# Polynomial of the scan's steps on GpSimd, function table loaded ahead of x, and norm sums at the second tile of both up stages

## The edit

The polynomial leaves VectorE's queue for GpSimd's, ahead of the masks, with a new semaphore `poly_new` on which VectorE waits before it puts the exponent back. GpSimd has the fused multiply-subtract of the two reduction steps as two instructions. SyncE loads the gains first, then the first part of x, then `lam`. ScalarE gets one small copy ahead of its first wait for data. In both up stages the one-column matmuls go from k = 10 of the first tile to k = 1 of the second, the wide one from k = 6 to k = 13 of the second; the root and the diagonal go behind the low half and the sum of the first output tile.

```diff
@@ sync
-            sp.dma_start(lam[:, :, :], t["lam"]).then_inc(s5_in, 16)
             sp.dma_start(par[:, 0:KT], t["par"][:, 0:KT]).then_inc(gains_in, 16)
...
             load_x(0)
+            sp.dma_start(lam[:, :, :], t["lam"]).then_inc(s5_in, 16)
@@ gpsimd, between the memsets of steps and of masks
+            LN2 = (0.693359375, -2.12194440e-4)
+            MAGIC = 1.5 * 2.0 ** 23
+            g.wait_ge(s5_in, 16)
+            chain(G.tensor_scalar(z(0), lam[:, 2, :], -87.3, 88.0, MAX, MIN))
+            chain(G.tensor_scalar(z(1), z(0), 1.0 / math.log(2.0), MAGIC, MUL, ADD))
+            chain(G.tensor_scalar(z(1), z(1), MAGIC, None, SUB))
+            for part in LN2:
+                chain(G.tensor_scalar(z(12), z(1), -part, None, MUL))
+                chain(G.tensor_tensor(z(0), z(0), z(12), ADD))
+            chain(G.tensor_scalar(z(2), z(0), 1.0 / 8, 1.0, MUL, ADD))
+            for k in range(7, 0, -1):
+                chain(G.tensor_tensor(z(2), z(2), z(0), MUL))
+                ins = G.tensor_scalar(z(2), z(2), 1.0 / k, 1.0, MUL, ADD)
+                if k > 1:
+                    chain(ins)
+                else:
+                    ins.then_inc(poly_new, 1)
@@ scalar
+            a.wait_ge(consts_ready, 1)
+            A.activation(sqt_root[:, 0:1], ones[:, 0:1], ACT.Copy)
             a.wait_ge(gains_in, 16)
             x_high(0)
@@ scalar, ffn
                 act_split(a, b_up + LEAD, 4, 0, range(1, 2))
-                act_norm(a, n)
                 act_split(a, b_up + LEAD, 4, 0, range(2, 3))
...
                     low_half(a, q_up, b_up + 2 + 4 * i)
+                    if isinstance(i, int) and i == 0:
+                        act_norm(a, n)
                     act_split(a, b_up + LEAD + 3, 4, i, range(0, 1))
@@ vector
-            v.wait_ge(s5_in, 16)
-            chain(V.tensor_scalar(z(0), lam[:, 2, :], -87.3, 88.0, MAX, MIN))
...
-            for part in LN2:
-                chain(V.scalar_tensor_tensor(z(0), z(1), -part, z(0), MUL, ADD))
...
+            v.wait_ge(poly_new, 1)
             chain(V.tensor_scalar(z(3).bitcast(i32), z(1), 127.0, None, ADD))
@@ vector, ffn
                 dve_split(v, b_up + LEAD, 4, 0, range(1, 2))
-                dve_diag(v, chain, n)
                 dve_split(v, b_up + LEAD, 4, 0, range(2, 3))
...
                     whole(i, 0)
                     if isinstance(i, int) and i == 0:
+                        dve_diag(v, chain, n)
                         dve_split(v, b_up + LEAD + 3, 4, i, range(0, 1))
@@ tensor, ffn
-                    if k == 10:
-                        pe_norm(p, n)
                 def second_rows(k):
-                    if k == 6:
+                    if k == 1:
+                        pe_norm(p, n)
+                    if k == 13:
                         pe_norm_wide(p, n)
```

More of the change, by code:

```diff
@@ L256, in hybrid_encoder @@
         xh_new, xl_new = sem("xh_new"), sem("xl_new")
+        poly_new = sem("poly_new")
         gains_in, gl_new, qk_scaled, sum_scaled = sem("gains_in"), sem("gl_new"), sem("qk_scaled"), sem("sum_scaled")
@@ L1227, in _ @@
             chain = Chain(v, dve_chain)
-            LN2 = (0.693359375, -2.12194440e-4)
-            v.wait_ge(s5_in, 16)
-            chain(V.tensor_scalar(z(0), lam[:, 2, :], -87.3, 88.0, MAX, MIN))
-            chain(V.tensor_scalar(z(1), z(0), 1.0 / math.log(2.0), MAGIC, MUL, ADD))
-            chain(V.tensor_scalar(z(1), z(1), MAGIC, None, SUB))
-            for part in LN2:
-                chain(V.scalar_tensor_tensor(z(0), z(1), -part, z(0), MUL, ADD))
[L1237 to L1240, removed]
             def x_low(k0, k1):
@@ L1982, in first_rows, with second_rows @@
                         p.wait_ge(xl_new, KT + layer * KT + {0: 4, 4: 8, 8: 12, 12: 14, 14: 15, 15: 16}[k])
-                    if k == 10:
+                def second_rows(k):
+                    if k == 1:
                         pe_norm(p, n)
-                def second_rows(k):
-                    if k == 6:
+                    if k == 13:
                         pe_norm_wide(p, n)
```

## The computation

```
for layer in (0, 1):
    u = rmsnorm(h, norm_mix[layer])
    h = h + (mLSTM and gated linear attention if layer == 0 else S5)(u)
    h = h + conv_ffn(rmsnorm(h, norm_ffn[layer]))      # up, causal conv of 3, silu * , down
return rmsnorm(h, norm_final)

rmsnorm(x, g) = x * rsqrt(mean(x * x) + EPS) * g
S5: dt = exp(log_dt); lam_bar = exp(lam * dt); b_bar = (lam_bar - 1) / lam * b
    x[t] = lam_bar * x[t-1] + b_bar u[t];  y = Re(c x) + d u; gelu; gated by sigmoid(y @ w_glu + b_glu)
```

## The kernel as it stood

| | us |
|---|---|
| median of 3 runs | 2108.86 |
| lowest and highest | 2106.55, 2109.66 |
| the profiled execution | 2109.98 |
| its span | 2108.3 |
| TensorE busy | 2047.2 (97%) |
| VectorE busy | 1595.7 (76%) |
| ScalarE busy | 1117.2 (53%) |
| GpSimd busy | 581.9 (28%) |

### One profiled run, no edit

The page is one execution under the profiler, slowest core; times in us unless marked ns, Lnnn a source line. Parts: engine busy times, 40 slices in busy tenths (PEclk is TensorE's granted clock), DMA queues, the critical chain, the costliest instruction groups (busy, mean ns, idle before and its releaser), DMA issues.

```text
span 2108.3 us, 40551 instructions
## 1 busy us (share of the span) xinstructions
PE 2047.2 (97%) x13014; PEld 1779.9 (84%) x13014; DVE 1595.7 (76%) x2231; ACT 1117.2 (53%) x1612; POOL 581.9 (28%) x686
## 2 busy tenths in 40 slices
PE   7999999999999999999999878999999999999997
PEld 6878877888888888888888777888888888888886
DVE  8876656888788888878888776888888888865554
ACT  5554345456666666654555314566566666644443
POOL 7996000970000000029776473300000000001110
PEclk9999999999999999999999889999999999999999
DMA  6455433556666555557887884555555555566664
GB/s 230 159 179 162 140 120 110 189 181 208 213 211 209 189 189 186 188 171 233 233 229 230 273 231 144 179 189 189 189 189 189 188 187 189 185 184 189 187 192 131
DMA packets 147452, 398.82 MB, mean 189 GB/s; under 512 B 23344, under 2 KB 48560, under 8 KB 147392
## 3 DMA queue, kind: packets, MB, share of 16 engines
q1 hardware_dynamic: 126464, 379.17, 56.4%
q10 hardware_dynamic: 20928, 18.88, 2.8%
HBM read 377.02 MB, written 18.87 MB: 188 GB/s over the span
## 4 chain that ended last, share of the span: by engine, by line
PE 84%; POOL 6%; DVE 5%; issue 2%; DMA 1%; ACT 1%; ACTq 0%; DVEq 0%; SPq 0%; POOLq 0%
PE bank L338 47%; PE bank L337 24%; PE bank L334 3%; DVE lo L316 2%; PE bank L335 1%; PE bank L1819 1%; PE bank L1821 1%; PE bank L1820 1%; PE bank L1848 1%; POOL nt L623 1%; DMA uu<-yg 1%; POOL nt L627 1%; POOL nt L625 1%; PE bank L2066 1%; POOL nt L636 0%
## 5 line engine op out<-in xcount | busy, mean ns | idle before, releaser
L316 DVE TENSOR_TENSOR lo<-raw,hi 128x1024 fp32r<-128x1024 f32 x698 | 898.2, 1293 | 192.2 <-ACT hi L309 178.4
L309 ACT ACTIVATE hi<-raw 128x1024 fp32r<-128x1024 f32 x698 | 733.9, 1057 | 399.0 <-PE bank L338 340.4
L338 PE MATMUL bank<-aa,hi 128*128 128x512 f32 x2588 | 907.0, 393 | 0.0
L338 PE MATMUL bank<-xx,hi 128*128 128x512 f32 x2236 | 785.2, 393 | 0.0
L337 PE MATMUL bank<-aa,lo 128*128 128x256 f32 x2588 | 724.9, 280 | 0.1
L337 PE MATMUL bank<-xx,lo 128*128 128x256 f32 x2236 | 626.8, 280 | 0.0
L338 PEld LDWEIGHTS bank<-aa,hi 128*128 128x128 f32 x2588 | 486.3, 188 | 102.5
L338 PEld LDWEIGHTS bank<-xx,hi 128*128 128x128 f32 x2236 | 420.3, 188 | 87.8
L337 PEld LDWEIGHTS bank<-aa,lo 128*128 128x128 f32 x2588 | 487.7, 188 | 6.4 <-DVE lo L316 0.4
L337 PEld LDWEIGHTS bank<-xx,lo 128*128 128x128 f32 x2236 | 421.8, 189 | 6.6 <-issue 0.4
L347 ACT ACTIVATE lowt<-bank 128x256 f32<-128x256 f32 x212 | 81.2, 383 | 238.7 <-PE bank L338 234.0
(11 more groups left out here) (341 smaller groups left out, 1906.5 us busy)
## 6 DMA issues: line engine op xcount, KB each, us to landing
raw<-in_up SPq DMA_DIRECT2D x344, 512.0 KB, 3.2
raw<-in_down SPq DMA_DIRECT2D x160, 448.0 KB, 3.5
raw<-in_w_in SPq DMA_DIRECT2D x98, 512.0 KB, 4.0
raw<-in_w_out SPq DMA_DIRECT2D x32, 512.0 KB, 3.8
raw<-in_down SPq DMA_DIRECT2D x32, 512.0 KB, 4.1
raw<-in_glu SPq DMA_DIRECT2D x32, 512.0 KB, 3.3
s_c<-cp ACTq DMA_DIRECT2D x16, 256.0 KB, 4.9
s_p<-ut ACTq DMA_DIRECT2D x32, 128.0 KB, 5.4
```

Source lines behind the costliest of these rows:

```text
L309: A.activation(hi[:, s, :], raw[:, s, :], ACT.Copy).then_inc(hi_done, 1)
L316: V.tensor_tensor(lo[:, s, :], raw[:, s, :], hi[:, s, :].bitcast(f32), SUB).then_inc(lo_done, 1)
L338: last = TE.matmul(bank[:, :], hi[:, s, w], x2(k)[:, :, :], start=False, stop=k == total - 1)
```

## Measured

New time over old: 1.0025, so close to no change.

The changed kernel is slower by a little: median 2113.85 us (2109.63 to 2115.91, 8 runs) against 2108.75 for the kernel before (2105.88 to 2109.66, 8 runs). The ratio is 1.0025, 95% interval 1.0016 to 1.0033, so 3.4 to 7.0 us. The forecast was 2111.4; the measured median lies inside the range, on the slow side. The profiled execution took 2113.71 (span 2111.8), 3.5 more in span than the one before.

A forecast was written before the change was run, and what follows sets the result against it. TensorE is busy 97% of the span, but GpSimd's finish sets the first stage's end. Against the profiled 2109.98: + 3.5 + 0.5 + 0.4 - 1.9 = + 2.5, 2112.5; expected median 2111.4, range 2104.5 to 2118.

The forecast's parts named there:

- GpSimd is where all work meets: First stage: GpSimd's finish at 125.87 sets when VectorE, ScalarE and TensorE go on; the change would make it 3.5 us later.
- masks and a small memset 9.5 us, as before: GpSimd's queue behind the polynomial: masks and memset keep their old duration, now running from 17.3 to 26.8.
- The other terms of the start: GpSimd before its chain: polynomial starts at 5.6 and takes 11.7 us, eight `rtmp` sums take 6.8; chain begins at 33.6.
- 32 to 36: Sign that the forecast is right: GpSimd's 128x64 memset falls at 32 to 36, with the idle time before it gone.
- The end: End of GpSimd's chain: about 13 operations left when VectorE falls idle at 123.4, 6.0 us at 0.47 each, ending at 129.4.
- first rival: GpSimd gets through faster, spared long waits beside VectorE, so the head start arrives: minus 4.2, median 2104.7; chance 0.13.
- VectorE's gain: VectorE's stream at the start: 2.7 us earlier, bounds 1.2 and 4.0, so idle from 123.4 instead of 126.14.
- The clock behind the stall: TensorE after its longer first-stage stall: 0.5 us more lost at the slow clock, between nothing and 1.65.
- First up stage: Moved norm matmuls, first up stage: a new wait of 0.63 at k = 15, 0.4 us lost, bounds 0 and 0.7.
- Second up stage: Moved norm matmuls, second up stage: 0.36 of shorter wait plus 1.55 of clock, 1.9 us gained, bounds 0 and 1.9.
- I take it that the clock stays up: Second up stage: TensorE's granted clock stays at 1.00 behind the shorter pause, worth 1.55 us.
- third rival: Second up stage: the clock drops in spite of the shorter pause, giving plus 4.4, median 2113.3; chance 0.12.

The follow-up runs named there:

- early exponents alone: Changed kernel with GpSimd's first two exponents issued behind the fourth of eight doublings instead of the sixth; 2107.41 us, ratio to the kernel before 0.9993.
- the kernel before with early exponents: Kernel before with one edit, GpSimd's first two exponents behind the fourth doubling instead of the sixth; 2107.51 us, ratio 1.0000.
- The masks late: Changed kernel with mask levels 3 to 6 and the `rtmp` sums put behind GpSimd's chain; 2107.39 us, ratio to the kernel before 0.9993.
- the head edits alone: Changed kernel with its up-stage edits undone, leaving the polynomial on GpSimd, table load and load order; 2115.64 us, ratio to the kernel before 1.0035.

## Afterwards

### Why the prediction was right, point by point

- **GpSimd is where all work meets.** Right for the change: TensorE's delay at 136.81 is 4.35, GpSimd's at its exponents 4.36, and early exponents alone took 6.4 us off. VectorE's time in hand was less secure than I wrote, as the kernel before with early exponents showed.
- **The step that failed: "masks and a small memset 9.5 us, as before".** They took 15.9 (18.64 to 34.52), and 14.2 in the second profile of the same kernel. Moved behind the polynomial they ran beside VectorE's stream of `lo` and other sums of two tensors, and selects that had taken 0.29 to 0.90 took up to 1.54 (1.62 in the second profile). I had charged that stream to the polynomial and the `rtmp` sums and forgotten the masks between them. The masks late, the sums with them, moved the chain's start from 37.47 to 24.05.
- **The other terms of the start.** First operation 5.80 (forecast 5.6); polynomial 12.8 (11.7: four operations were held, one for each `lo`, where I had counted two), 11.8 in the second profile; `rtmp` 2.9 (6.8: the price from dense stretches was too high), 5.1 in the second profile. Together the chain started 3.9 later than forecast, at 37.47, outside the 32 to 36 that I had named as a sign. That the sums took back 3.9 of the 6.4 us by which the masks were too cheap was luck.
- **The end.** 14 operations were left when VectorE fell idle, at 0.46 each (forecast 13 at 0.47), so the chain ended at 130.2 and not 129.4. By the forecast's own method a start 3.9 later leaves 17 (13 and 3.9 by 0.85, less 0.4 us of a later VectorE), 8.0 us; the same operations of the chain before that took 86.2 instead of 88.6, as the 5.81 of before did not come again and the longest was 3.25. That is the first rival's mechanism at a small size, 1.5 us, and it hid part of the failed step. It was luck too: in the second profile of the head edits alone 16 operations were left, and the exponents came at 131.25.
- **VectorE's gain.** The fourth `lo` ended at 18.59 (18.5), `poly_new` was reached at 20.84 (20.8) without a wait, idle from 123.77 (123.4), and from 124.67 in the second profile. TensorE's first matmul is at 9.76 (9.7).
- **The clock behind the stall.** The first up stage begins 5.04 later, less 4.35: 0.69 (0.5). Between the second profiles of both kernels it is 5.14 less 3.70: 1.44. GpSimd's delay and this term, 4.0 together in the forecast, are thus 5.0 and 5.1 for the changed kernel; for the head edits alone, where the up stage begins 4.5 and 6.6 later, they differ more.
- **First up stage.** 0.32 lost (0.4), with a wait of 0.55 at k = 15 (0.63).
- **Second up stage.** 1.84 gained in the profile (1.9), but only its smaller part is the edit's: 0.24 to 0.29 where the clock did the same in both (14.33 against 14.05 to 14.08 kept, 15.88 to 15.91 against 15.62 to 15.64 fallen). "I take it that the clock stays up" was wrong as a rule: the same kernel did both, and in three of the seven profiles with this wait the clock fell in spite of the shorter pause, as the third rival said. (That rival's + 4.4 leaves out the 0.36 of the shorter wait, which the fall doesn't take away; by the forecast's own terms it is + 4.0.)
- **The sum.** By the two profiles 4.35 + 0.69 + 0.32 - 1.84 = 3.5 (forecast 2.5), the difference of the spans. With 0.27 in place of 1.84 it is 5.1, which is what the medians of eight runs show (2113.85 less 2108.75). The 2.6 us that separate the forecast from the medians would then be 1.0 of GpSimd and of the clock behind its stall, and 1.6 of the second up stage's clock. That is argued and not shown: it takes this clock to do the same in the median run of both kernels. If it fell as often as in the profiles (4 of 5, and 3 of 7), the sum would be about 4.5, and the interval of 3.4 to 7.0 holds both.

By the Trainium skill, SBUF — State Buffer, the section Who interferes with whom, VectorE and GpSimd contend for a shared port pair, VectorE among others with instructions of two SBUF inputs, and with these only against a GpSimd operation that reads SBUF. The traces agree for `lo` (an operation held to 1.10 to 1.54, a memset beside it at 0.16) and in the other direction (`lo` at 2.06 beside the exponents). They disagree for `x_low`, which reads two SBUF tensors and held nothing up (0.30 to 0.39): here the measurement decides. This is no rule for its kind of instruction: beside the multiply-adds on `cgv`, which read two as well, operations of the chain took some 0.6 in the changed kernel, against 0.46 beside an idle VectorE.

### What to carry to other kernels

Work moved ahead of a queue delays and re-times everything behind it: price each instruction behind it by what the other engines do at its new time, not by its old duration. Where two engines end within a few microseconds of each other, relieving one buys little until the other is relieved too; the same head start was worth a loss with GpSimd late and 2.5 us with GpSimd early. Compare stages, not spans, when an untouched stage varies more than the edit is worth.

### What the runs showed of the hardware that I had not expected

- Whether the granted clock falls behind a pause of 1.3 to 1.6 us differs from one execution to the next: the same kernel with the same pause kept 1.00 in one profile and fell to 0.50 in another. The Trainium skill, TensorE: Matmul & The Clock Gate, Part 1, calls the gate's window free-running, not restarted by a kernel; that fits, and no run here shows the window itself.
- A stall can cost twice, and the second cost is no fixed sum. In the first stage, behind 2.54 to 2.60 us TensorE worked some 3.3 us at 1.2 GHz in five profiles, and behind 2.53 not at all in a sixth; behind 3.69 it was at least 6.2 us, behind 7.64 to 11.37 (four profiles) 4.4 to 6.1; behind 1.51 to 1.90 the clock did not fall (three profiles).
- GpSimd slows VectorE as well: two 512-wide operations of GpSimd took 2.03 and 2.04 instead of some 1.05, and the two `lo` beside them 2.06 each instead of 1.31 to 1.49.
